# Expert stage of a two-block transformer on one core: the gather turned round, four banks for the scatter, another order on TensorE

### What does this kernel compute?

```python
D_MODEL = 1024; N_GROUPS = 4; EXPERTS_PER_GROUP = 8; TOP_K = 2
D_EXPERT = D_MODEL // 2
# for each token t and each of its two experts e, with weight g[t, e]:
x[t] += g[t, e] * ((silu(h[t] @ w1[e]) * (h[t] @ w3[e])) @ w2[e])
```

### What does the change do?

**Operands of the gather.** The turned tokens are no longer kept in fp32 but as two f32r parts: ScalarE copies the upper part out of PSUM, VectorE subtracts it from what lies there and keeps the rest as the lower part. Each of the four chunks now takes two halves on each engine (before: one half on each). The selection is written as f32r (`SELR`) and becomes the stationary operand; half a chunk's part, 128 x 512, is the moving one. A half of the gather is thus 8 f32r matmuls 128 x 128 x 512 (4 chunks, 2 parts) in place of 16 fp32 ones 128 x 128 x 128.

**Turning the result.** It now has tokens on the partitions, so each half is copied to SBUF by ScalarE (`XT`), turned by four transposes (`turn_tokens`), and copied to `XG` by VectorE (half 0) or ScalarE (half 1).

**Order of TensorE's work in the loop.** The second half of the gather is split: chunks 0 and 1 after the transposes of the hidden values, chunks 2 and 3 after `w2`. Then `turn_tokens(0)`, `turn_selection`, `turn_tokens(1)`, scatter.

**Scatter.** Tile m goes to one of four banks (the two of `ps1`, the two of `ps0`, in turn) and waits for the addition of tile m-4. The next pass's `w13` waits for the additions of tiles 4 and 5 (for its first and second half), the gather for all.

**Ahead of the loop.** The sums of places come before the fourth chunk's transposes, and VectorE makes that chunk's lower part after the gates.

```diff
+        SELR = at("selection", 1024, 4 * P, f32r)
+        tokens_low = at("tokens_low", 3584, 12 * P, f32r)
+        tokens_up = at("tokens_up", 14336 + 24576, 3 * D, f32r)
+        XT = H[:, 6:8, 0:NL]
...
+        def token_part(x, c, q):
+
+            if x == 0 and c < 3:
+                return tokens_up[:, c * D + q * 4 * P:c * D + (q + 1) * 4 * P].rearrange("p (a b) -> p a b", a=2)
+            if x == 0:
+                return mp[:, 2 * q:2 * q + 2, NL:NL + 2 * P]
+            if c < 2:
+                return x_tails[:, 4 * q:4 * q + 4, NL + c * P:NL + (c + 1) * P]
+            at = (c - 2) * D + q * 4 * P
+            low = tokens_low[:, at:at + 4 * P] if at < 12 * P else mp[:, 1, 0:4 * P]
+            return low.rearrange("p (a b) -> p a b", a=2)
...
+        def scatter_bank(m):
+
+            return ps[1 - m // 2 % 2][:, 512 * (m % 2):512 * (m % 2) + 512]
...
-            def gather(half):
+            def gather(half, chunks):
+                for c in chunks:
+                    for x in range(2):
+                        tokens = token_part(x, c, half)
+                        out = ps[0][:, 512 * half:512 * half + 512].rearrange("p (a b) -> p a b", a=tokens.shape[1])
+                        last = nc.tensor.matmul(out, SELR[:, c * P:(c + 1) * P], tokens,
+                                                start=c == 0 and x == 0, stop=c == 3 and x == 1)
+                if chunks[-1] == 3:
+                    last.then_inc(m_xg, 1)
+
+            def turn_tokens(half, n):
+                pe.wait_ge(m_xt, 2 * n + (half - 1))
                 for k in range(4 * half, 4 * half + 4):
-                    for c in range(4):
-                        last = nc.tensor.matmul(ps[0][:, k * P:(k + 1) * P], htok(c, k), SEL[:, c * P:(c + 1) * P],
-                                                start=c == 0, stop=c == 3)
-                last.then_inc(m_xg, 1)
+                    last = nc.tensor.transpose(ps[0][:, k * P:(k + 1) * P], XT[:, half, (k % 4) * P:(k % 4 + 1) * P], ident)
+                last.then_inc(m_tt, 1)
...
                 for w13 in range(2):
+                    pe.wait_ge(m_add, 8 * i + (w13 + 1))
...
-                pe.wait_ge(m_add, 8 * i + 1)
-                gather(0)
+                pe.wait_ge(m_add, 8 * i + 4)
+                gather(0, range(4))
...
+                gather(1, range(2))
...
-                gather(1)
+                gather(1, range(2, 4))
+                turn_tokens(0, i + 2)
 
                 pe.wait_ge(m_w, i + 1)
+                turn_selection()
+                turn_tokens(1, i + 2)
+
                 pe.wait_ge(m_pick, i + 1)
-                turn_selection()
-
                 pe.wait_ge(m_ysv, i + 1)
                 for m in range(KD):
-                    if m < 2:
-                        pe.wait_ge((m_xga, m_xgv)[m], i + 2)
-                    if m >= 2:
-                        pe.wait_ge(m_add, 8 * i + m)
+                    if m in (2, 3):
+                        pe.wait_ge((m_xgv, m_xga)[m - 2], i + 2)
+                    if m >= 4:
+                        pe.wait_ge(m_add, 8 * i + (m + 1))
...
+            def gathered(half, n):
+                act.wait_ge(m_xg, 2 * n + (half - 1))
+                act.activation(XT[:, half, :], ps[0][:, 512 * half:512 * half + 512], ACT.Copy).then_inc(m_xt, 1)
+
+            def keep_tokens(n):
+                act.wait_ge(m_tt, 2 * n)
+                act.activation(scr[:, 512:1024], ps[0][:, 512:1024], ACT.Copy).then_inc(m_xga, 1)
...
+            def lower_tokens(c):
+                for q in range(2):
+                    dve.wait_ge(htk_a, 2 * c + q + 1)
...
+            def keep_tokens(n):
+                dve.wait_ge(m_tt, 2 * n - 1)
+                nc.vector.tensor_copy(scr[:, 0:512], ps[0][:, 0:512]).then_inc(m_xgv, 1)
```

More of the change, by code:

```diff
@@ L163, in sem @@
             return es.enter_context(nc.semaphore(name))
+        with ExitStack() as place:
+            x_tails = place.enter_context(nc.sbuf_tensor("x_tails", [P, KD, T], f32r))
         X = sb("X", [P, KD, T])
@@ L892, in _ @@
                 last.then_inc(ht, 1)
-            pe.wait_ge(htk_a, 1)
-            pe.wait_ge(htk_v, 1)
-            for k in range(KD):
-                last = nc.tensor.transpose(ps[0][:, k * P:(k + 1) * P], H[:, k, 3 * P:4 * P], ident)
-            last.then_inc(ht, 1)
             pe.wait_ge(r_mask, 1)
@@ L926, in _ @@
             pe.wait_ge(m_sel, 1)
-            gather(0)
-            gather(1)
+            gather(0, range(4))
+            gather(1, range(4))
             turn_selection()
+            turn_tokens(0, 1)
+            turn_tokens(1, 1)
             with pe.Fori(0, total) as i:
@@ L2002, in _ @@
             nc.vector.tensor_tensor(dif, m2, m1, ALU.subtract).then_inc(re1, 1)
-            for c in range(4):
-                dve.wait_ge(ht, c + 1)
-                nc.vector.tensor_copy(htok_half(c, 1), ps[c % 3][:, 512:1024].rearrange("p (a b) -> p a b", a=2))\
-                    .then_inc(htk_v, 1)
+            def lower_tokens(c):
+                for q in range(2):
+                    dve.wait_ge(htk_a, 2 * c + q + 1)
+                    low = token_part(1, c, q)
+                    n = low.shape[1]
+                    whole = ps[c % 3][:, 512 * q:512 * q + 512]
+                    if n == 2:
+                        nc.vector.tensor_tensor(low, whole.rearrange("p (a b) -> p a b", a=2),
+                                                token_part(0, c, q).bitcast(fp32), ALU.subtract).then_inc(htk_v, 1)
+                    else:
+                        nc.vector.tensor_tensor(low, whole.rearrange("p (a b) -> p a b", a=4),
+                                                tokens_up[:, c * D + q * 512:c * D + q * 512 + 512].bitcast(fp32)
+                                                .rearrange("p (a b) -> p a b", a=4), ALU.subtract).then_inc(htk_v, 1)
+            for c in range(3):
+                lower_tokens(c)
             dve.wait_ge(re2, 2)
@@ L2017, in _ @@
             link(nc.vector.tensor_tensor(gate[:, :, :], OH1, OH2, ALU.add))
+            lower_tokens(3)
             dve.wait_ge(r_pos, 1)
```

65 lines of the change are left out of this document (28 added, 37 removed).

### What does the profiler show before the change?

How to read it: one execution, slowest core, us unless ns; L and a number is a source line. 1 busy time by engine, 2 the same in 40 slices (tenths; PEclk the granted TensorE clock), 3 DMA queues, 4 the chain that set the end, 5 groups by cost and what they waited for, 6 DMA issues and landing times.

```text
span 3202.1 us, 42037 instructions
## 1 busy us (share of the span) xinstructions
PE 2970.2 (93%) x17158; PEld 2241.0 (70%) x17158; DVE 958.7 (30%) x1378; ACT 877.6 (27%) x1415; POOL 930.2 (29%) x707
## 2 busy tenths in 40 slices
PE   6999889998999999899889999998877899999998
PEld 4887678887888888687667778886745645454453
DVE  2505541022110211423531232121494322223224
ACT  3226441123221222325442232223333111111121
POOL 3323223333223223432224444445572000000011
PEclk9999999999999999899999999998988799999999
DMA  5124321111112111123222222322211688888840
GB/s 198 63 72 169 108 67 64 67 53 53 66 49 76 66 51 61 62 80 117 98 67 85 87 85 91 106 84 94 68 43 60 288 327 359 358 358 328 357 166 27
DMA packets 62184, 406.49 MB, mean 127 GB/s; under 512 B 7232, under 2 KB 8656, under 8 KB 18160
## 3 DMA queue, kind: packets, MB, share of 16 engines
q1 hardware_dynamic: 57600, 393.77, 33.0%
q0 software_dynamic: 1872, 6.72, 0.6%
q10 hardware_dynamic: 2592, 4.30, 0.4%
HBM read 402.66 MB, written 2.10 MB: 126 GB/s over the span
## 4 chain that ended last, share of the span: by engine, by line
PE 78%; issue 8%; DVE 7%; POOL 3%; ACT 2%; ACTq 0%; DMA 0%; POOLq 0%; DVEq 0%
PE ps L553 45%; PE ps L942 7%; PE ps L917 4%; PE ps L965 4%; PE ps L712 3%; POOL half_slots L1440 3%; PE ps L739 3%; PE ps L693 2%; DVE second_block L1912 2%; PE ps L1010 2%; PE ps L982 2%; PE ps L581 2%; DVE X L2085 1%; PE ps L570 1%; PE ps L598 1%
## 5 line engine op out<-in xcount | busy, mean ns | idle before, releaser
L553 PE MATMUL ps<-h_parts,half_slots 128*128 128x512 f32 (+1 forms) x6240 | 1233.1, 359 | 44.7 <-POOL half_slots L1440 14.5
L553 PEld LDWEIGHTS ps<-h_parts,half_slots 128*128 128x128 f32 x6240 | 1039.7, 191 | 239.7 <-issue 38.3
L1440 POOL TENSOR_TENSOR half_slots<-ring,half_slots 128x1024 fp32r<-128x1024 f32 (+3 forms) x292 | 631.4, 2163 | 961.2 <-ACT half_slots L1077 960.9
L1077 ACT ACTIVATE half_slots<-ring 128x1024 fp32r<-128x1024 f32 (+3 forms) x292 | 280.3, 961 | 1340.8 <-PE ps L553 1330.0
L553 PE MATMUL ps<-hidden_parts,half_slots 128*128 128x512 f32 (+1 forms) x1584 | 305.1, 355 | 0.0
L553 PEld LDWEIGHTS ps<-hidden_parts,half_slots 128*128 128x128 f32 x1584 | 261.0, 188 | 43.6
L553 PE MATMUL ps<-y_parts,half_slots 128*128 128x512 f32 (+1 forms) x1152 | 230.5, 361 | 9.9 <-DVE y_parts L1766 9.7
L553 PEld LDWEIGHTS ps<-y_parts,half_slots 128*128 128x128 f32 x1152 | 193.9, 192 | 44.5 <-issue 11.7
L942 PE MATMUL ps<-second_block,scratch 128*64 128x512 f32 x1024 | 223.3, 593 | 1.2 <-DVE scratch L2056 0.6
L1428 POOL COPY second_block<-second_block 128x512 f32<-128x512 f32 x4 | 2.5, 628 | 700.6 <-ACT second_block L1046 700.6
L942 PEld LDWEIGHTS ps<-second_block,scratch 128*64 128x64 f32 x1024 | 86.5, 137 | 130.6 <-issue 130.6
(11 more groups left out here) (265 smaller groups left out, 2907.3 us busy)
## 6 DMA issues: line engine op xcount, KB each, us to landing
second_block<-experts SPq DMA_DIRECT2D x192, 1024.0 KB, 8.0
ring<-stream SPq DMA_DIRECT2D x146, 1024.0 KB, 4.9
ring<-stream SPq DMA_DIRECT2D x16, 768.0 KB, 4.2
ring<-stream SPq DMA_DIRECT2D x16, 640.0 KB, 3.9
ring<-stream SPq DMA_DIRECT2D x16, 512.0 KB, 3.6
first_block<-bias POOLq DMA_DIRECT2D x16, 384.0 KB, 4.4
second_block<-w_gate SPq DMA_DIRECT2D x4, 1024.0 KB, 8.0
X<-xT ACTq DMA_DIRECT2D x8, 256.0 KB, 9.2
```

The costliest lines, as they stand in the source:

```text
L553: last = nc.tensor.matmul(ps[s % 2][:, a:b], part(x, s)[:, k, :], parts[y][:, tile + k, a:b], start=start and k == 0 and n == 0, stop=stop ...
L1077: act.activation(part(0, s), raw_half(s), ACT.Copy).then_inc(hi_done, 1)
L1440: nc.gpsimd.tensor_tensor(part(1, s), raw_half(s), part(0, s).bitcast(fp32), ALU.subtract)\
```

### How long did it take before?

| | us |
|---|---|
| median of 3 runs (3204.34 to 3209.13) | 3204.75 |
| the profiled execution, its own time | 3203.88 |
| its span in the trace | 3202.1 |
| TensorE busy | 2970.2 (93%) |
| VectorE / ScalarE / GpSimd busy | 958.7 / 877.6 / 930.2 |
| HBM read | 402.66 MB |

### Did it help?

The kernel now needs 2.4% less time.

| | before | after |
|---|---|---|
| median of 4 runs, us | 3204.55 (3199.3 to 3209.13) | 3129.64 (3121.92 to 3130.71) |
| ratio, 95% interval | | 0.9764 [0.975, 0.9779] |
| the profiled execution, its own time | 3203.88 | 3128.75 |
| its span in the trace | 3202.1 | 3127.0 |
| from the first pass to the first work behind the loop | 574.37 | 500.33 |

The change is faster by 2.2 to 2.5%, and the forecast of 3130 stands 0.4 us beside the median. The two spans differ by 75.1 us, and the loop by 74.0 (574.37 - 500.33).

A forecast was written before the change was run, and what follows sets the result against it. A pass is bound by the chain of engine work and waits, not the weights: 4.7 us saved over 15 passes (70.5) plus 3.65 in the last gives 74.2, so 3203.9 becomes 3129.7, forecast 3130 us; range 3114 to 3160.

The forecast's parts named there:

- The bound: Expert loop: engines' chain sets a pass, not TensorE's share or the weights; 35.85 us falls to 31.1.
- Gather(0) at 0.23 a matmul: Loop's first gather half: 8 f32r matmuls at 0.23 us each, ending at T = 15.74 instead of 17.56.
- Rival 1: Gather: pieces of the moving operand cost double, 0.44 us a matmul; pass 34.1 us, time 3177; chance 0.11.
- The idle time ahead of `w2`: Before w2: four gather matmuls hide ScalarE's copy, filling 0.74 us idle; w2 starts at T = 17.28, 1.6 earlier.
- The scatter's releaser: Behind w2: VectorE's lower part releases the scatter at T = 26.9, not TensorE's 2.3 us of work.
- The slack: TensorE before the scatter: 0.3 us to spare, so 8 new transposes at 0.11 us spacing cost nothing.
- The additions: Scatter on four banks: VectorE's additions follow every 0.65 us without gaps; next pass at T = 31.1.
- The weights: Weight loads: no bound yet; 12 DMAs at 423 GB/s take 29.7 us, the pass length where they would bind.
- rival 2: Weight loads: 351 GB/s is a ceiling, so a pass stays at 35.85 us and time at 3204; chance 0.03.
- Rival 3: Loop: TensorE falls to its lower clock through w13; pass 45 us, time 3350; chance 0.04.
- Ahead of the loop: Before the first pass: 2.6 us later to the first selection, 2.7 saved after; net nothing, bounds -2 to +3.
- The other half: Ahead of the loop: from first gather to first pass 7.7 us, against 10.4 before.

The follow-up runs named there:

- e6_upper_only: The changed kernel without the lower part of the tokens in the gather, 8 of 16 matmuls a pass left out; 3111.44 us, one run.
- e3_one_gather: The changed kernel with the gather's second half in one piece behind w2; 3138.1 us, ratio 0.9788 to the kernel before.
- e7_twice_turned: The changed kernel with eight more transposes of the selection in each pass, result unread; 3137.15 us, one run.
- e8_halves_upper: The changed kernel with expert output in halves on ScalarE and VectorE and the tokens' lower part left out of the gather; 3097.82 us, one run.
- e9_chunk_first: The changed kernel with the old order ahead of the loop (fourth chunk's transposes before the sums, its lower part before the gates); 3123.33 us, one run.

### Why was the prediction right?

Taken by its own steps, from the rows above (T from the start of a pass):

- *The bound.* That the time lies in the chain of a pass, and neither in TensorE's share nor in the weights, held. It shrank by 4.67 us a pass (4.7 forecast), the loop by 74.04 (74.2 with the last pass).
- *Gather(0) at 0.23 a matmul.* 2664.67 and 2664.91, the second with its moving operand in four pieces, stand 0.24 apart. Gather(0) starts at T = 13.88 and the transposes at 15.83 (15.74 forecast). `e6_upper_only` bears the price out by taking it away. Rival 1 falls. Its 0.44 was misread as the price of an fp32 matmul: the trace has two records for each fp32 matmul of the source (L993 makes 16 products and has 32 records; the 64 of `w13` and the 32 of `w2` are records too), so an fp32 matmul of that size takes some 0.88, and the old gather's 16 of 128 columns took 0.23 each (3.68 us). The new ones take the same 0.23 for 512 columns, and there are half as many.
- *The idle time ahead of `w2`.* Filled: `w2` at 17.30 (17.28 forecast), no wait on the row of its matmuls (its first weight load waits 0.37 for ScalarE's copy, under the gather's last matmul). `e3_one_gather` has the 0.74 back.
- *The scatter's releaser.* It came 9.71 behind the start of `w2` (9.62 forecast), and VectorE's lower part ends at 2677.09, where the last four transposes end too. The row of the scatter names no releaser; `e6_upper_only`, whose scatter comes at the same +9.71, names the lower part. The slack was mis-sized: 0.43 by `e7_twice_turned`, not 0.3. It cost nothing, since the term only said that the transposes are free, and they are.
- *The additions.* One group without gaps, as forecast; each takes 0.61 (4.87 / 8), not 0.65. That brings tile 3's addition 0.16 nearer, and the next pass gives it back: it starts 0.92 behind the last tile's first load (2680.51 to 2681.43), not 0.77. Why it does is not shown; its row names no engine (0.18, issue). So the 0.09 lost ahead of the scatter stays, and the next pass comes at +13.90 behind `w2`, forecast +13.82.
- *The weights.* 405 GB/s over a pass, at a share of 0.98, so 351 was demand and no ceiling, as the prediction argued from one stretch at 423; rival 2 falls. The rule that it was weighed against, of the Trainium skill (DMA: Bandwidth & Descriptors, Where 436 GB/s comes from), some 358 GB/s for a core's transfers from HBM, does not hold here with one core at work. The prediction's other bound, that a pass can shrink to 29.7 before the weights set its length, is too high for 16 passes, by an estimate from `e8_halves_upper`: its loads have 11 us to spare at such a pass, so they could fall behind by another 0.7 a pass (11 / 15) before TensorE waited.
- *The clock.* 1.00 from 2541 to 3020. Rival 3 falls: it priced a fall that did not come.
- *Ahead of the loop.* Here the working failed, with little effect. "2.6 us later on the path to the first selection" measured 0.6 (18.37 before, 18.96 after): VectorE had waited 2.88 for the sums of places, and the subtractions fill time that had been idle; the new order brings the sums early enough that no wait is left (L2065 has none). I had read the edit as a price and not looked whether VectorE waited there. The other half, 7.7 from the gather to the first pass, measured 7.9. In place of nothing the stretch gave back 1.96; the bounds were -2 to +3. The profiled execution itself came to the routing 1.23 later, which hides most of that: -74.0 - 2.0 + 1.2 leaves 0.3 of the 75.1 to small differences.
- *The number.* That 3130 lies 0.4 beside the median is partly luck. The 1.96 that was not forecast and the 1.23 of a later start partly cancel in the profiled execution, and the four runs spread over 8.8 us (3121.92 to 3130.71). The length of a pass is what the prediction got right by its steps.

### What carries over to other kernels?

Two banks between TensorE and VectorE made the two engines take turns here; two more were worth 1.70 us a pass, not far from the 2.23 of the cheaper gather and the new order. Which tiles go first to a bank that a copy must leave decides whether both gains come in full. Work that nobody waits for is best put ahead of an instruction whose wait for another engine it can cover; here that was worth 0.42 us a pass. Before charging an added instruction on a path, look whether its engine stands idle further on for something else: that wait takes the price first. And full DMA engines do not yet mean that a pass waits for its loads: compare when a load lands with when it is used.

### What did the runs show of the hardware that was not expected?

- The lower clock lasted through different numbers of the same matmuls. In the change TensorE ran 8 matmuls of 512 columns at 0.50, behind an idle time of 6.37 us, and in `e9_chunk_first` 13 of the same, behind one of 4.55. The difference, 5 x 0.2 = 1.0 us, is nearly all of the 1.1 by which the gather took longer. In five more runs with the change's order the rise came at the eighth or ninth.
- An f32r matmul of 512 columns took the same 0.23 us as an fp32 one of 128 (two records of 0.11 in the trace), and a moving operand in four pieces of 128 values cost no more than a contiguous one (0.24 and 0.23).
- The DMA engines held 422 GB/s at a share of 1.01 over 200 us of `e8_halves_upper`, with TensorE's reads of the same buffers beside it, and each load landed 11 us or more before TensorE used it.
